# GpSimd adds the seventh tile of squares, and constant products stand in TensorE's waits of the norms

## The diff under test

In the norms marked `wide` and in the twin norm, GpSimd adds the squares of tile 6 as well, and TensorE sums `ssq` and tile 7 only. A new function `busy` multiplies the identity by 128 columns of constants into bank 7, which nobody reads, a given number of times. It is called between the sums of `ssq` and of tile 7 (4 times, 8 in f1), ahead of the wait for the reciprocal (3), and behind the spreading (7); in the twin norm 2, 4 and 7 times. The other norms stay as they were.

```diff
--- before.py
+++ after.py
@@ -487,7 +487,13 @@
             e.wait_ge(*pool.now())
             e.tensor_tensor(n.ssq[:, :n.t], n.ssq[:, :n.t], n.tm[j % 2][:, :n.t], ALU.add).then_inc(*pool.up(("ss", n.tag, j)))
 
-        def norm_sum(e, n, b):
+        def busy(e, n):
+            claim(e, 7)
+            for _ in range(n):
+                e.matmul(BK[7][:, 0:128], con("ident"), cst[:, 0:128], start=True, stop=True)
+            bank[7] = None
+
+        def norm_sum(e, n, b, between=4):
 
             claim(e, b)
             bank[b] = (act, ("root", n.tag))
@@ -498,19 +504,26 @@
                     mm = token_sums(e, b, n.tm[j % 2][:, :n.t], w, j == 0, j == 7)
                     mm.then_inc(*pe.up(("ss", n.tag, j), *([("ms", n.tag)] if j == 7 else [])))
                 return
-            e.wait_ge(*pool.of(("ss", n.tag, 5)))
+            added = 6 if n.wide else 5
+            e.wait_ge(*pool.of(("ss", n.tag, added)))
             token_sums(e, b, n.ssq[:, :n.t], w, True, False)
-            for j in (6, 7):
+            if n.wide:
+                busy(e, between)
+            for j in range(added + 1, 8):
                 e.wait_ge(*act.of(("sq", n.tag, j)))
                 mm = token_sums(e, b, n.tm[j % 2][:, :n.t], w, False, j == 7)
             mm.then_inc(*pe.up(("ms", n.tag)))
 
         def norm_turn(e, n, b, last=None):
 
+            if n.wide:
+                busy(e, 3)
             e.wait_ge(*vec.of(("rs", n.tag)))
             spread(e, b, n.st, n.nt).then_inc(*pe.up(("turned", n.tag)))
             assert n.b == b
             bank[b] = (vec, last or ("xs", n.tag, 7))
+            if n.wide:
+                busy(e, 7)
 
         def norm_root(e, n, b):
 
@@ -986,7 +999,7 @@
                     e.wait_ge(*act.of(("osq", h, j)))
                     e.wait_ge(*pool.now())
                     e.tensor_tensor(ssq[:, :], ssq[:, :], pr[j % 2][:, :], ALU.add).then_inc(*pool.up(("vsum", h, j)))
-            for j in range(1, 6):
+            for j in range(1, 7):
                 norm_add(e, n_f0, j)
             end(pool, "ret")
 
@@ -1600,19 +1613,20 @@
         def twin_pe(e):
             claim(e, 5)
             w = con("one1024")[:, 0:1]
-            e.wait_ge(*pool.of(("ss", "fin", 5)))
+            e.wait_ge(*pool.of(("ss", "fin", 6)))
             token_sums(e, 5, ssq[:, :], w, True, False)
-            e.wait_ge(*pool.of(("sg", 5)))
+            busy(e, 2)
+            e.wait_ge(*pool.of(("sg", 6)))
             token_sums(e, 5, sqg[:, :], w, False, False, 4)
-            for j in (6, 7):
-                e.wait_ge(*act.of(("sq", "fin", j)))
-                token_sums(e, 5, tm[j % 2][:, :], w, False, False)
-                e.wait_ge(*act.of(("sg", j)))
-                mm = token_sums(e, 5, pr[j % 2][:, :], w, False, j == 7, 4)
-            mm.then_inc(*pe.up(("ms", "fin")))
+            e.wait_ge(*act.of(("sq", "fin", 7)))
+            token_sums(e, 5, tm[1][:, :], w, False, False)
+            e.wait_ge(*act.of(("sg", 7)))
+            token_sums(e, 5, pr[1][:, :], w, False, True, 4).then_inc(*pe.up(("ms", "fin")))
+            busy(e, 4)
             claim(e, 4)
             e.wait_ge(*vec.of(("rs", "e")))
             spread(e, 4, n_e.st, 4).then_inc(*pe.up(("turned", "e")))
+            busy(e, 7)
             bank[4] = (vec, ("xs", "e", 7))
             bank[5] = (act, ("root", "fin"))
 
@@ -2242,7 +2256,7 @@
             ffn_pe(e, f0, lambda e, *key: piece_pe(e, PIECES[key]) if key in PIECES else None)
             end(pe, "ffn0")
             s5_pe(e)
-            norm_sum(e, n_f1, 5)
+            norm_sum(e, n_f1, 5, 8)
             norm_turn(e, n_f1, 5)
             ffn_pe(e, f1)
             twin_pe(e)
```

## The computation

```
def rms_norm(x):
    xf = x.astype(jnp.float32)
    return (xf * lax.rsqrt(jnp.mean(xf * xf, axis=-1, keepdims=True) + EPS)).astype(x.dtype)

def modulate(x, g, shift, scale):
    return rms_norm_2(x, g) * (1 + scale) + shift

def first_block(...):
    ...
    return rms_norm(x) * final_norm_g

def second_block(...):
    ...
        h = modulate(x, norm1_g[layer], sh1, sc1)
```

## The kernel as it stood

| What | Value |
|---|---|
| device time, median of 3 runs (lowest to highest) | 3008.19 us (3003.02 to 3009.43) |
| the profiled execution's own time; its span | 3005.71 us; 3003.9 us |
| mean granted TensorE clock | 0.979 |
| TensorE products (PE), busy | 2930.3 us, 98% of the span |
| TensorE weight loads (PEld) | 2445.1 us, 81% |
| VectorE (DVE) | 1785.7 us, 59% |
| ScalarE (ACT) | 1104.3 us, 37% |
| GpSimd (POOL) | 408.6 us, 14% |

### One profiled run, no edit

The page is one execution under the profiler, slowest core; times in us unless marked ns, Lnnn a source line. Parts: engine busy times, 40 slices in busy tenths (PEclk is TensorE's granted clock), DMA queues, the critical chain, the costliest instruction groups (busy, mean ns, idle before and its releaser), DMA issues. The chain is left out here.

```text
span 3003.9 us, 37649 instructions
## 1 busy us (share of the span) xinstructions
PE 2930.3 (98%) x15078; PEld 2445.1 (81%) x15078; DVE 1785.7 (59%) x2509; ACT 1104.3 (37%) x1578; POOL 408.6 (14%) x390
## 2 busy tenths in 40 slices
PE   6999999999999999999999999999999999999999
PEld 5778777888879878888768888889998887788887
DVE  7456557675656567776536586664774536554443
ACT  3233234333332342323424442334554437442322
POOL 0100110885732100001000000000000103100000
PEclk9999999999997999999989999999999999999999
DMA  6444332555647455554314355543553531123332
GB/s 269 143 141 139 101 111 93 160 171 183 220 139 245 161 183 166 160 166 147 123 53 141 109 186 176 183 160 121 179 178 99 152 96 54 37 91 98 93 97 84
DMA packets 123310, 421.00 MB, mean 140 GB/s; under 512 B 21520, under 2 KB 21520, under 8 KB 122368
## 3 DMA queue, kind: packets, MB, share of 16 engines
q1 hardware_dynamic: 102096, 369.67, 39.0%
q0 software_dynamic: 11056, 41.95, 4.2%
q10 hardware_dynamic: 9984, 6.97, 0.7%
HBM read 401.31 MB, written 19.86 MB: 140 GB/s over the span
## 5 line engine op out<-in xcount | busy, mean ns | idle before, releaser
L121 DVE TENSOR_TENSOR wl<-raw,wh 128x1024 fp32r<-128x1024 f32 x506 | 655.7, 1296 | 480.9 <-ACT wh L118 461.3
L112 PE MATMUL bk<-HH,wh 128*128 128x512 f32 x2176 | 864.8, 397 | 15.5 <-ACT HH L118 8.0
L112 PE MATMUL bk<-HH,wl 128*128 128x512 f32 x2176 | 857.5, 394 | 0.0
L112 PE MATMUL bk<-HL,wh 128*128 128x512 f32 x2176 | 843.2, 392 | 0.0
L118 ACT ACTIVATE wh<-raw 128x1024 fp32r<-128x1024 f32 x506 | 531.2, 1051 | 417.2 <-PE bk L112 409.9
L112 PEld LDWEIGHTS bk<-HH,wh 128*128 128x128 f32 x2176 | 416.1, 191 | 108.5 <-ACT HH L118 9.7
L112 PEld LDWEIGHTS bk<-HH,wl 128*128 128x128 f32 x2176 | 415.4, 191 | 87.6
L112 PEld LDWEIGHTS bk<-HL,wh 128*128 128x128 f32 x2176 | 411.9, 189 | 86.0 <-issue 1.0
L124 DVE CUSTOM_DVE_ANT_0 ttr<-ar,cB 128x1024 f32<-128x1024 f32 x240 | 311.1, 1296 | 2.2
L112 PE MATMUL bk<-gh,wh 128*128 128x512 f32 x704 | 274.2, 390 | 0.0
L112 PE MATMUL bk<-gh,wl 128*128 128x512 f32 x704 | 273.9, 389 | 0.0
(11 more groups left out here) (313 smaller groups left out, 3862.3 us busy)
## 6 DMA issues: line engine op xcount, KB each, us to landing
raw<-in_wts_dram SPq DMA_DIRECT2D x506, 512.0 KB, 3.6
ar<-in_ada_dram SPq DMA_DIRECT2D x176, 512.0 KB, 4.2
first<-in_ada_dram SPq DMA_DIRECT2D x16, 512.0 KB, 15.3
F_d<-CA POOLq DMA_DIRECT2D x8, 512.0 KB, 5.0
E_d<-stg POOLq DMA_DIRECT2D x16, 256.0 KB, 4.5
M_d<-K_d POOLq DMA_DIRECT2D x8, 512.0 KB, 11.2
EB<-E_d POOLq DMA_DIRECT2D x8, 512.0 KB, 6.5
EB<-M_d POOLq DMA_DIRECT2D x8, 512.0 KB, 7.7
```

Source lines behind the costliest of these rows:

```text
L112: return Nothing() if self.e is None else self.e.matmul(*a, **k)
L121: return Nothing() if self.e is None else self.e.tensor_tensor(*a, **k)
```

## Timing with the edit

The kernel needs nearly the same time, 0.37% less.

The changed kernel takes 2993.61 us (median of 8 runs, 2990.92 to 2996.44). The kernel before, run beside it, now has a median of 3004.10 us over 8 runs (2993.78 to 3009.43), three of which are those known before. The ratio is 0.9963, with a 95% interval of 0.9951 to 0.9976: 11.1 us less, between 7.2 and 14.7.

A forecast was written before the change was run, and what follows sets the result against it. With TensorE busy 98% of the span, only its waits and slow clock could be won. 10.4 + 2.3 - 1.3 - 1.5 = 9.9 us, less some 2 us, gave 3000 us, range 2995 to 3006.

The forecast's parts named there:

- 52 slow products at 0.20 us each, 10.4 us, if the fillers hold the clock: Behind f0, s5, f1, twin norm and f3: 128x512 products start 0.43 us apart, 0.23 at full clock; 10.4 us won.
- Only the 128x512 products were priced at the low clock: In the five norms, the slow-clock gain counted 52 such products, 0.20 us each, 10.4 us.
- The twin norm's sums are the chain, 2.3 us more: Twin norm: two groups of sums go to GpSimd; last sum ends near 1438.1 instead of 1440.4, 2.3 us won.
- f0 pays 1.3 us for a tile that GpSimd gets too late: In f0, TensorE waits for GpSimd's 1.29 us addition of the sixth tile's square; last sum ends about 1.3 us later.
- The fillers overshoot their waits by 1.5 us in all: In the norms, 3 and 7 fillers overshoot waits by 0.1 to 0.4 us a norm, about 1.5 us in all.
- Some two microseconds off for a clock that might not hold in part: Some 2 us taken off the gain, as f0's new wait and sparse fillers may let the clock fall in part.
- The level: Whole kernel: the time before was taken as 3008.19 us, and the forecast of 3000.0 us lies 8.2 us below.

## Review

### Why the forecast had the direction right and the size too small

The main cause of the measured gain is TensorE's clock. Before, it fell in each of the five norms that nothing else overlaps (granted clock 0.50), and the first 7 to 14 products behind each started 0.43 us apart instead of 0.23. Constant products into an unread bank fill the waits, and the products behind the norm start at full clock. With the fillers left out and the additions kept, the kernel took 3003.24 us beside 3005.57 us before, 3.0 us less; with the fillers kept and the additions left out, 8.4 us less; with both, 11.1 us less. The Trainium skill, in "TensorE: Matmul & The Clock Gate", section "What's actually happening", says that the low clock is the array's default state and activity releases it, at half rate or at full rate. The traces agree: f1's first products ran at 0.50 before, and at 1.00 behind fillers.

The profiled execution of each kernel says where the time went. Each norm, in us, from VectorE's last step on the residual to the first product that takes HH, and from there over the first 16 products:

| Norm | to the first product: before | changed | first 16 products: before | changed |
|---|---|---|---|---|
| f0 | 5.35 | 8.17 | 6.17 | 3.75 |
| s5 | 5.50 | 5.50 | 6.59 | 3.76 |
| f1 | 7.09 | 6.64 | 5.54 | 3.80 |
| twin | 9.83 | 7.06 | 5.81 | 3.76 |
| f3 | 5.96 | 5.50 | 5.21 | 3.77 |
| sum | 33.73 | 32.87 | 29.32 | 18.84 |

Point by point:

- **52 slow products at 0.20 us each, 10.4 us, if the fillers hold the clock.** Right: the first products became 29.32 - 18.84 = 10.5 us shorter, 2.4 of it in f0. The products were counted in the same execution that is compared here; with the fillers left out and the additions kept, 6 to 13 products were slow behind a norm, so the count is one draw.
- **Only the 128x512 products were priced at the low clock.** This step failed by what it left out. In f1, the twin norm and f3 the clock had fallen before the spreading, which took 1.12 us there and 0.65 at full clock, and the first product came 0.45 us or so later for it. The changed kernel won that too, 1.4 us in the three norms.
- **The twin norm's sums are the chain, 2.3 us more.** Right. From the last step on the residual to the end of the last sums it took 6.23 us before and 3.92 after, 2.3 us less. With the additions alone the whole norm fell from 15.64 to 13.10 us, with the fillers as well to 10.82.
- **f0 pays 1.3 us for a tile that GpSimd gets too late.** The wait was right (1.20 us) and its consequence too small. The sums ended 1.5 us later, but the first product started 2.8 us later. Some 3 us behind the wait the clock fell from 1.00 to 0.50; the last fillers ahead of the spreading, the spreading itself and the seven fillers behind it (2.63 us in place of 1.73) then ran at the lower level and delayed what followed. So f0, forecast to win, lost: 11.52 us before, 11.92 after. With f0's seventh tile put back on TensorE the norm took 9.11 us, and the whole kernel 14.4 us less than before (between 9.9 and 18.6). That the wait brought the clock down is likely and not proven.
- **The fillers overshoot their waits by 1.5 us in all.** This step failed, and it is the largest term that was mis-sized. Where the clock is up, three fillers take 0.91 us, seven take 1.73 us, and both end inside the wait: in s5 the spreading starts 0.05 us after the reciprocal is done, and the first product 0.06 us after HH is written (0.05 us before). s5 took 5.50 us to its first product with fillers and without, so no overshoot was measured there. Only in f0 did fillers delay anything. The forecast took 0.24 us a filler and the idle time that the trace prints, 0.6 and 1.6 us; that alone is 0.2 us a norm or 1.0 in all, and not 1.5. And the room was larger than the printed idle time: in s5 the spreading is listed with 0.65 us, but the fillers started 0.49 us after it did.
- **Some two microseconds off for a clock that might not hold in part.** It was taken from no row, but its cause came true: f0 lost 1.5 us more than the 1.3 that it was charged. That the size came near is luck, as the same code of the twin norm lost the clock in another kernel's profile (12.17 us in place of 10.82).
- **The level.** The 3000.0 us stood on 3008.19 us, a median of three runs that was high: with 8 runs the kernel before has 3004.10 us, with 19 others 3005.57. The same 8.2 us from 3004.10 would have been 2995.9. So about 4 us of the 6.4 us by which the time was missed are the level. The rest is the gain, forecast at 8.2 us and measured at 11.1 by the ratio (10.5 by the two medians). In the traces the difference is the 1.5 us of overshoot that did not come and the 1.4 us of spreading that was left out.

### What to carry to other kernels

Where a busy TensorE must wait a few microseconds for other engines, look at the clock of the products behind the wait, not at the wait: here filling five waits with products that nobody reads gave 8 of 11 us. The fillers cost nothing where they ended before the awaited tile was there, as in s5; at the lower clock seven of them took up to 3.20 us in place of 1.73 and became the delay themselves. Whatever else TensorE runs at the low clock in such a place, here the spreading, belongs in the price. And before a sum is moved to a slower engine, check for every place where the helper is used that the last input comes early enough: the same addition is hidden in f3, where the last two squares start 5.4 us apart, and is a new 1.20 us wait in f0, where tiles arrive in pairs and they start 1.7 us apart.

### What the runs showed of the hardware that was not expected

- A busy TensorE can lose its clock. In the twin norm of the kernel before, PE shows no idle time between the last products and the end of the sums, yet the groups of eight one-column passes went from 1.03 to 1.22 and 1.85 us, and the clock from 1.00 to 0.50. Here the Trainium skill, "TensorE: Matmul & The Clock Gate", section "HAM oscillation — how this bites in real kernels", tells of idle gaps that bring the clock down; this trace has the same fall without such a gap.
- The hold isn't certain: the same code of the twin norm ran its seven last fillers in 1.73 us in the profile of the changed kernel and in 3.10 us in that of the kernel with f0's seventh tile put back.
- Runs of one kernel differ with the clock: 19 runs of the kernel before spread from 2997.36 us at a mean granted clock of 0.983 to 3011.24 us at 0.978. The S5 stage is one place of it (in one profile each, 186.56 us before, 186.06 with the additions only, 182.75 in the changed kernel, 183.06 with f0's seventh tile put back, 178.95 with the fillers and no additions). Whether the fillers ahead of that stage also shorten its slow part is open; it was not tried.
- GpSimd's addition of 128x512 elements took 1.27 to 1.29 us where VectorE's takes 0.69 us, 1.8 to 1.9 times; this one was expected. The Trainium skill, "GPSIMD Engine Reference", section "Elementwise — side-by-side cycle accounting", measured 1.96 times for a larger tile; the trace comes near it.
